# Steps of attention in pairs, four turn banks and one score bank, weight and value parts made later

### Which function is being tuned?

```python
def stick_breaking_attention(q, k, v):
    # A[t,s] = beta[t,s] * prod_{s<j<t} (1-beta[t,j]), s<t only
    for t0 in range(0, S, BLOCK):
        kend = t0 + BLOCK
        z = jnp.einsum('bthd,bshd->bhts', q[:, t0:kend], k[:, :kend]) * scale
        mask = s_idx < t_idx
        log_beta = jax.nn.log_sigmoid(z)
        log_rem = jnp.where(mask, jax.nn.log_sigmoid(-z), 0.0)
        after = lax.cumsum(log_rem, axis=3, reverse=True) - log_rem
        w = jnp.where(mask, jnp.exp(log_beta + after), 0.0)
        outs.append(jnp.einsum('bhts,bshd->bthd', w, v[:, :kend]))

def mixer_stick_breaking(h, w_in, w_out):
    q, k, v, g = jnp.split(h @ w_in, 4, axis=-1)
    return (stick_breaking_attention(q, k, v) * silu(g)) @ w_out

def reference(x, a_norm, a_w_in, a_w_out, ..., final_norm):
    x = x + mixer_stick_breaking(rmsnorm(x, a_norm[0]), a_w_in[0], a_w_out[0])
    return rmsnorm(x, final_norm)
```

### What was edited?

TensorE's and ScalarE's loops now take two steps an iteration; VectorE's and SyncE's still take one. TensorE turns the blocks of steps n + 2 and n + 3, runs three projection matmuls, the scores of step n + 10, the rest of the projections of both steps, both weighings, and then the scores of step n + 11. ScalarE takes both high parts, the first sigmoid, stores, value differences' and projections' high parts, the second sigmoid, and only then the weights' high parts and the rest. There are four turn banks (with four pairs of buffers for the parts) instead of three, one score bank instead of two, and one o_stage buffer instead of two. The weights' parts come two steps later, the value differences' low parts one step later.

```diff
-AT_RT = BASE + 56 * KB
+AT_RT = [(BASE + a * KB, BASE + b * KB) for a, b in ((56, 58), (60, 62), (64, 66), (82, 92))]
...
-LEAD_SCORES = 9
+LEAD_SCORES = 10
 LEAD_TURN = 2
 LEAD_SCAN = 6
-RU, RZ, RT, RO, RP = 3, 2, 3, 2, 2
+RU, RZ, RT, RO, RP = 3, 1, 4, 1, 2
+PAIR = 2
+FILL_FIRST = 3
...
-FILL_NUM, FILL_DEN = 677, 200
+FILL_NUM, FILL_DEN = 675, 200
...
-HI_W = {n + 5: t for n, t in LOAD_W.items()}
-LO_W = {n + 7: t for n, t in LOAD_W.items()}
+HI_W = {n + 7: t for n, t in LOAD_W.items()}
+LO_W = {n + 9: t for n, t in LOAD_W.items()}
...
-PAIR_LO = each_head((-10, -7, -3, 4))
+PAIR_LO = each_head((-9, -6, -2, 5))
...
-        row_ps = z_ps + t_ps[:2]
-        v_ps = p_ps + [t_ps[2], o_ps]
-        y_ps = [p_ps, z_ps, t_ps[:2], [t_ps[2], o_ps]]
+        row_ps = t_ps
+        v_ps = p_ps + [z_ps[0], o_ps]
+        y_ps = [p_ps, z_ps + t_ps[3:], t_ps[:2], [t_ps[2], o_ps]]
...
-                for n in range(-LEAD_SCORES, NS):
+                for n in range(-LEAD_SCORES, NS, PAIR):
+                    for m in range(n, n + PAIR):
+                        if inside(m + LEAD_TURN):
+                            if m + LEAD_TURN == 2:
+                                pe.wait_ge(s_vT, 1)
+                            turn(m + LEAD_TURN)
+                    begin, end = filled(n - 1), filled(n + PAIR - 1)
+                    middle = min(begin + FILL_FIRST, end)
+                    project(begin, middle)
                     if inside(n + LEAD_SCORES):
                         scores(n + LEAD_SCORES)
-                    if inside(n + LEAD_TURN):
-                        if n + LEAD_TURN == RT - 1:
-                            pe.wait_ge(s_vT, 1)
-                        turn(n + LEAD_TURN)
-                    project(filled(n - 1), filled(n))
-                    put_out(out_filled(n - 1), out_filled(n))
-                    if inside(n):
-                        weigh(n)
+                    project(middle, end)
+                    put_out(out_filled(n - 1), out_filled(n + PAIR - 1))
+                    for m in range(n, n + PAIR):
+                        if inside(m):
+                            weigh(m)
+                    if inside(n + 1 + LEAD_SCORES):
+                        scores(n + 1 + LEAD_SCORES)
...
-                for n in range(-LEAD_SCORES, LAST_PIECE_STEP + 1):
+                for n in range(-LEAD_SCORES, LAST_PIECE_STEP + 1, PAIR):
+                    pair = range(n, n + PAIR)
                     ended = chunk_end(n - 1) if inside(n - 1) else None
                     if ended is not None:
                         empty(ended)
+                    for m in pair:
+                        if inside(m + LEAD_TURN):
+                            hi(m + LEAD_TURN)
                     if inside(n + LEAD_SCORES):
                         stick(n + LEAD_SCORES)
                     if ended is not None:
                         store_o(ended)
-                    if inside(n + LEAD_TURN):
-                        hi(n + LEAD_TURN)
-                    for g in MADE_LOW.get(n - 1, []):
-                        store_made(g)
-                    for g in GROUPS_DONE.get(n, []):
-                        made_high(g)
-                    if n in HI_W:
-                        weight_hi(HI_W[n])
-                    if n in PAIR_HI:
-                        dv_hi(*PAIR_HI[n])
...
+                    for m in pair:
+                        for g in MADE_LOW.get(m - 1, []):
+                            store_made(g)
+                        if m in PAIR_HI:
+                            dv_hi(*PAIR_HI[m])
+                    for m in pair:
+                        for g in GROUPS_DONE.get(m, []):
+                            made_high(g)
+                    if inside(n + 1 + LEAD_SCORES):
+                        stick(n + 1 + LEAD_SCORES)
+                    for m in pair:
+                        if m in HI_W:
+                            weight_hi(HI_W[m])
...
```

More of the change, by code:

```diff
@@ L294, in all_stages @@
         u_t = [[place(nc, f"u{n}_{r}", [P, CH], F32, AT_U + 2 * KB * (CB * n + r)) for r in range(CB)] for n in range(RU)]
-        rt_hi = [place(nc, f"r_turned_hi{n}", [P, CH], F32R, AT_RT + 4 * KB * n) for n in range(RT)]
-        rt_lo = [place(nc, f"r_turned_lo{n}", [P, CH], F32R, AT_RT + 4 * KB * n + 2 * KB) for n in range(RT)]
+        rt_hi = [place(nc, f"r_turned_hi{n}", [P, CH], F32R, at[0]) for n, at in enumerate(AT_RT)]
+        rt_lo = [place(nc, f"r_turned_lo{n}", [P, CH], F32R, at[1]) for n, at in enumerate(AT_RT)]
         o_st = [place(nc, f"o_stage{n}", [P, CH], F32, AT_OST + 2 * KB * n) for n in range(RO)]
@@ L616, in _ @@
                         sp.wait_ge(s_gst, stores_through(GROUP_OF["g", LAST_G - 1, NC - 1]))
-                        for par in range(2):
-                            sp.wait_ge(s_oout[par], 32 * 2 * LAST_G * NC // 2)
+                        for par in range(RO):
+                            sp.wait_ge(s_oout[par], 32 * 2 * LAST_G * NC // RO)
                         load_group(0, slice(0, LAST_G), s_in[0])
@@ L1051, in _ @@
                         store_o(ended)
-                    if inside(n + LEAD_TURN):
-                        hi(n + LEAD_TURN)
-                    for g in MADE_LOW.get(n - 1, []):
-                        store_made(g)
-                    for g in GROUPS_DONE.get(n, []):
-                        made_high(g)
-                    if n in HI_W:
-                        weight_hi(HI_W[n])
-                    if n in PAIR_HI:
-                        dv_hi(*PAIR_HI[n])
[L1062 to L1067, removed]
+                    for m in pair:
[11 more added lines that the diff above has]
+                            weight_hi(HI_W[m])
+                        if m in SUM_AT:
+                            piece_start(SUM_AT[m])
+                        if m in GATE_AT:
+                            piece_high(GATE_AT[m])
+                        if m - 4 in WO_AT:
+                            out_weight_high(WO_AT[m - 4])
                 for t in range(1, TG):
```

### Where does the old version spend its time?

One profiled execution on the slowest core, in us unless ns is written; L12 is line 12 of the kernel. 1 busy time (PEld: TensorE's weight loads), 2 busy tenths in 40 slices (PEclk: granted clock), 3 DMA queues, 4 the chain that ended last, 5 costly groups with the idle time before them and its releaser, 6 DMA issues.

```text
span 1670.1 us, 23300 instructions
## 1 busy us (share of the span) xinstructions
PE 1647.5 (99%) x8600; PEld 1377.3 (82%) x8600; DVE 1351.8 (81%) x1885; ACT 906.1 (54%) x1779; POOL 224.3 (13%) x212
## 2 busy tenths in 40 slices
PE   8999999999999999999999999999999999999998
PEld 7888878888888888888888888888888888778786
DVE  5535379889898988989888998898988888956765
ACT  6635256655665565656565555566565656651122
POOL 0020012110111011101110211011201110008400
PEclk9999999999999999999999999999999999999999
DMA  9858534252524243334334351425243335398632
GB/s 316 266 166 285 175 119 147 81 152 67 155 77 132 80 136 106 97 101 127 113 90 121 95 145 58 145 77 145 76 126 107 114 95 163 124 357 269 228 140 107
DMA packets 164225, 237.09 MB, mean 142 GB/s; under 512 B 49936, under 2 KB 91920, under 8 KB 164112
## 3 DMA queue, kind: packets, MB, share of 16 engines
q1 hardware_dynamic: 94624, 160.03, 30.8%
q10 hardware_dynamic: 69488, 75.58, 15.2%
HBM read 155.78 MB, written 79.76 MB: 141 GB/s over the span
## 4 chain that ended last, share of the span: by engine, by line
PE 90%; DVE 3%; DMA 3%; issue 1%; ACT 1%; SPq 1%; POOL 0%; ACTq 0%; DVEq 0%
PE proj_ps L740 29%; PE turn_ps L767 14%; PE z_ps L758 7%; PE z_ps L757 7%; PE o_ps L782 7%; PE o_ps L781 7%; PE proj_ps L695 5%; PE o_ps L695 3%; PE turn_ps L695 3%; PE turn_ps L811 3%; PE proj_ps L811 2%; PE z_ps L811 2%; DMA wo_raw<-in_w_out 1%; DMA qk_lo_cols<-made_lo 1%; DVE o_part_hi L1187 1%
## 5 line engine op out<-in xcount | busy, mean ns | idle before, releaser
L933 ACT ACTIVATE u<-z_ps 128x512 f32<-128x512 f32 (+3 forms) x640 | 341.8, 534 | 410.3 <-PE z_ps L758 407.8
L1158 DVE TENSOR_TENSOR_SCAN u<-u,u 128x512 f32<-128x512 f32 x384 | 490.9, 1279 | 0.0
L1163 DVE TENSOR_TENSOR r_turned_lo<-turn_ps,r_turned_hi 128x512 fp32r<-128x512 f32 (+3 forms) x640 | 381.1, 596 | 105.6 <-ACT r_turned_hi L939 100.6
L939 ACT ACTIVATE r_turned_hi<-turn_ps 128x512 fp32r<-128x512 f32 (+3 forms) x640 | 340.1, 531 | 59.0 <-issue 46.2
L767 PE MATMUL turn_ps<-ident,u 128*128 128x128 f32 x2176 | 343.1, 273 | 0.0
L671 POOL TENSOR_SCALAR w_raw<-w_raw,a_norm_col 128x128 f32<-128x128 f32 x192 | 166.8, 889 | 1208.4 <-DMA w_raw<-in_w_qkg 1208.4
L740 PE MATMUL proj_ps<-hT_hi,w_hi 128*128 128x512 f32 x768 | 320.2, 417 | 0.0
L740 PE MATMUL proj_ps<-hT_lo,w_hi 128*128 128x512 f32 x768 | 319.9, 417 | 0.0
L740 PE MATMUL proj_ps<-hT_hi,w_lo 128*128 128x512 f32 x768 | 319.8, 416 | 0.0
L767 PEld LDWEIGHTS turn_ps<-ident,u 128*128 128x128 f32 x2176 | 267.8, 140 | 59.2 <-DVE u L1158 0.3
L781 PE MATMUL o_ps<-r_turned_hi,dv_head 128*128 128x512 f32 (+3 forms) x640 | 230.6, 360 | 5.1 <-ACT o_stage L945 2.0
(11 more groups left out here) (122 smaller groups left out, 1646.3 us busy)
## 6 DMA issues: line engine op xcount, KB each, us to landing
qk_hi_cols<-made_hi ACTq DMA_DIRECT2D x64, 256.0 KB, 2.5
qk_lo_cols<-made_lo ACTq DMA_DIRECT2D x64, 256.0 KB, 3.1
x_T<-in_xT SPq DMA_DIRECT2D x30, 512.0 KB, 6.1
w_raw<-in_w_qkg SPq DMA_DIRECT2D x24, 512.0 KB, 3.5
x_rows<-in_x SPq DMA_DIRECT2D x16, 512.0 KB, 4.7
v_rows<-v_stage ACTq DMA_DIRECT2D x32, 256.0 KB
v_here<-v_rows SPq DMA_DIRECT2D x64, 128.0 KB, 2.8
v_next<-v_rows SPq DMA_DIRECT2D x64, 128.0 KB, 3.2
```

The lines of the kernel that those rows point to most:

```text
L933: nc.scalar.activation(u_t[(m // CB) % RU][STEPS[m][3]][:, 0:w], z_ps[m % RZ][:, 0:w], ACT.Sigmoid, scale=-Z_SCALE).then_inc(s_u, 1)
L939: nc.scalar.activation(rt_hi[m % RT][:, 0:w], t_ps[m % RT][:, 0:w], ACT.Copy).then_inc(s_hi, 1)
L1158: nc.vector.tensor_tensor_scan(u, u, other, start, ALU.mult, op).then_inc(s_r, 1)
L1163: nc.vector.tensor_tensor(rt_lo[m % RT][:, 0:w], t_ps[m % RT][:, 0:w], as_f32(rt_hi[m % RT][:, 0:w]), ALU.subtract).then_inc(s_lo, 1)
```

### How long did it take before?

| | before |
|---|---|
| median of 3 runs | 1672.78 us (1670.83 to 1673.14) |
| the profiled execution | 1671.81 us, its span 1670.1 us, granted clock 0.998 |
| PE busy | 1647.5 us, 99% |
| PEld busy | 1377.3 us, 82% |
| DVE busy | 1351.8 us, 81% |
| ACT busy | 906.1 us, 54% |
| POOL busy | 224.3 us, 13% |

### What was expected?

The prediction took TensorE to bound the attention stage. It summed -4.5 (visible waits) - 4.5 (changes of group) + 1 (single score bank) = -8 us, forecasting 1665 us, range 1652 to 1678.

### Faster or slower?

New time over old: 1.0066, so slower.

| | before | after |
|---|---|---|
| median | 1670.83 us (1670.5 to 1673.14, 5 runs) | 1681.1 us (1680.4 to 1686.63, 5 runs) |
| the profiled execution, its span | 1671.81 us, 1670.1 us | 1686.63 us, 1684.9 us |
| DVE busy | 1351.8 us | 1338.4 us |
| ACT busy | 906.1 us | 894.9 us |

The ratio is 1.0066 (95% interval 1.0052 to 1.0080): the kernel became slower by 10 to 11 us, where 1665 us was forecast. The profiled execution of after is the slowest of its five, so sums read from its trace can be a little larger than those of the median.

The account below looks back on a forecast made before the run.

Parts of the forecast that it names:

- the change can only win what TensorE loses: Attention stage, 900 to 1200 us: TensorE busy without a gap, VectorE about 10% and ScalarE about 40% to spare; no size.
- The rival that was named: Score bank: queued ScalarE work makes TensorE wait 0.05 us in each of 320 pairs, 16 us, giving 1689 us; slower 0.16.
- the 1 us that the prediction's sum had for the bank: Single score bank: the sigmoid fits between scores unless ScalarE is late with a store or high part; 1 us lost.
- The gain at the changes of group: TensorE's seams: pairs have six changes of group where two steps had eight, 0.007 us each, winning 4.5 us.
- The gain at visible waits: TensorE's waits for low parts and o_stage, 230 to 1500 us: most of 6 us goes, winning 4 to 5 us.

### Why was the prediction wrong?

**The main cause.** The change puts ScalarE's high part of a weight tile behind the second sigmoid of a pair, and that sigmoid waits for the last scores TensorE makes in the pair. VectorE runs its own program order, with the low part of the same tile two steps later, and ahead of the low part of the turned block of the next step. When the high part falls on an even step, the low part falls on the first step of the very next pair, VectorE stands up to 4.1 us before it, and after it must still do 1.23 us of w_lo, 1.28 us of scan and 0.67 us of low part before TensorE can weigh the pair's second step. TensorE stalls 0.4 to 1.7 us each time: ten tiles on even steps, ten stalls, 12.2 us in the trace; twelve tiles on odd steps, no stall. (A step is one block of attention weights; TensorE and ScalarE take two an iteration, an even one and the odd one behind it.) Two edits, each alone, remove the loss: the weights' low parts one step later give 1667.2 us (0.9974 of the kernel before, 0.9963 to 0.9984), the weights' high parts ahead of the second sigmoid 1665.3 us (0.9967, 0.9953 to 0.9981), against 1.0066 (1.0052 to 1.0080) as changed. The difference of ratios, 0.9 to 1.0%, is 15 to 17 us. The ten stalls give nearly all of it: idle time is counted from the modelled end of a matmul, and from start to start each stall costs 0.26 to 0.29 us more than the idle time, against the same matmuls unstalled, so ten cost about 15 us; behind one of them the clock fell and cost another 1.7 us in this trace.

The Trainium skill states the rule underneath, in "PSUM — Partial Sum Buffer", section "Engine vs sequencer instructions": "ScalarE/VectorE/GpSimdE queues are strict FIFO." The trace agrees: for 4.05 us, while the scan and the low part stand behind w_lo in its order, VectorE does nothing at all.

**The step that failed: that the change can only win what TensorE loses, since VectorE and ScalarE have time to spare.** The prediction read 10% idle VectorE and 40% idle ScalarE in the middle of the attention that way, and with it put the new places of the weights' parts at nothing, without naming them. Spare time is an average; the wait that ends last was that of VectorE behind one high part, with 4 us in one piece where the average gives 0.2 us a step. The prediction priced delays of ScalarE's queue only through the score bank and TensorE's next scores. It did not follow the chain from TensorE's last scores over the second sigmoid, the weight's high part, its low part and the next low part back to TensorE.

**The rival that was named did not happen either.** The prediction's way to slower was TensorE waiting 0.05 us for the one score bank in each of 320 pairs, 16 us. In the trace after, TensorE's matmuls waited for the sigmoid 0.9 us in all between 230 and 1500 us, and 1.8 us where the attention begins (1.06 us at 213.23 and 0.77 us at 227.30), where they waited 1.2 us before. That is 1.5 us more in all than before, near the 1 us that the prediction's sum had for the bank. Even 1.05 us of extra work put ahead of the second sigmoid made the kernel faster.

**The gain at the changes of group is there, but its size was not isolated.** The prediction gave 4.5 us to having six changes between groups of matmuls in a pair instead of eight, 0.014 us a pair. A full pair takes 4.07 us from turn to turn in the trace after:

```profile
914.15 1.03 PE L769 MATMUL turn_ps<-ident,u 128*128 128x128 f32 x8
...
918.22 0.93 PE L769 MATMUL turn_ps<-ident,u 128*128 128x128 f32 x7
```

Two full steps of before, from the turn at 900.54 us, take 4.11 us for the same 14 matmuls and 8 transposes:

```profile
904.65 0.60 PE L767 MATMUL turn_ps<-ident,u 128*128 128x128 f32 x4
```

With one projection matmul more it is 4.32 us after against 2.29 + 2.06 = 4.35 before. So the full pairs, about a quarter of all, became 0.03 to 0.05 us shorter, two to three times what was priced; the others were not compared. With the weights' low parts one step later, the kernel is 0.26% below before, 4.3 us; with the high parts moved ahead instead, 0.33%, 5.5 us. Those are sums of all effects left, so their nearness to 4.5 us does not confirm the term, and no run changed the number of changes of group alone.

**The gain at visible waits was mis-sized.** The prediction took 4 to 5 us off TensorE's waits for low parts and o_stage, since a block is turned further ahead of its weighing. Those for o_stage did shrink, from 2.8 to 0.9 us. Those of the weight loads for the low parts grew from 4.7 to 23.1 us as changed, and are still 7.0 us with the weights' low parts one step later and 5.6 us with the high parts ahead. TensorE's matmuls themselves stood idle 5.1 us between the first and the last weighing before, 16.6 us as changed, and 3.5 and 3.3 us with the two edits: even there the term is under 2 us instead of 4 to 5. The order of TensorE gives VectorE about 1.5 us more for each block (turn to weighing takes 6.9 us instead of 5.5 for the blocks turned at 914.15 and 900.54 us), but at each of the ten stalls VectorE stands longer than that before w_lo, 2.6 to 4.1 us.

**The value differences' low parts** were not priced by the prediction. Put back one step on their own, they left the kernel at 1.0071 of before (1.0052 to 1.0090), so they neither cost nor win anything measurable. VectorE's wait for value rows fell from 17.6 to 7.5 us, and its wait for the high parts of value differences grew from 2.8 to 19.8 us.

### What carries over to other kernels?

When work is moved in one engine's program order, follow what each engine that consumes it has queued behind it, back to the busiest engine; idle share does not bound the cost. Where one engine's loop takes two steps an iteration and another's takes one, a fixed lag in steps is a different lag in time for even and odd steps, so check the worse parity, and look for stalls that only part of the tiles show. A reordering that measures slower may hide a gain: here one constant, or the order of two calls, turned 0.66% slower into 0.26 to 0.33% faster.

### What did the runs show of the hardware?

The granted clock fell behind some stalls and not behind others. After TensorE's wait that ended at 346.98 us (1.68 us, the longest of the ten), the windows of the trace after read:

```profile
346.00:347.00 1.00, 0.03 (x1) 0.03 (x1) 1.00 (x3) 0.00 (x0) 0.00 (x0) 1.00 0.88 199
347.00:348.00 1.00, 1.00 (x4) 0.91 (x5) 1.00 (x1) 0.00 (x0) 0.00 (x0) 0.71 0.95 356
348.00:349.00 1.00, 1.00 (x6) 0.80 (x5) 1.00 (x3) 0.46 (x1) 0.00 (x0) 0.50 0.53 152
349.00:350.00 1.00, 1.00 (x7) 1.00 (x5) 1.00 (x3) 0.73 (x2) 0.00 (x0) 0.50 0.11 29
350.00:351.00 1.00, 1.00 (x4) 0.82 (x4) 1.00 (x2) 0.60 (x1) 0.00 (x0) 0.59 0.67 207
351.00:352.00 1.00, 1.00 (x6) 0.79 (x5) 1.00 (x2) 0.24 (x1) 0.00 (x0) 1.00 0.59 180
```

The figure right behind POOL's is the clock: 0.50 is the lower level, 1.2 of 2.4 GHz. Over these microseconds it took away 0.29 + 0.50 + 0.50 + 0.41 = 1.7 us, as much as the stall itself. The same stall stands in the trace of the kernel with the value differences' low parts put back, and there the clock stayed at 1.00 from 344 to 352 us, so a short stall sometimes costs double and sometimes not. In the trace after the clock fell again behind TensorE's 2.26 us of idle time that ended at 1565.60 us:

```profile
1567.00:1568.00 1.00, 1.00 (x4) 0.71 (x4) 0.43 (x3) 0.44 (x3) 0.00 (x0) 0.50 1.10 349
```

Before, it fell at 1481 us behind 1.96 us of idle time; with the weights' low parts one step later, 2.50 us of idle time at 1484 us left it at 1.00.

A busy share of 100% also hid a difference. Before, and with the weights' low parts one step later, TensorE shows about 300 us busy in 300, yet it started 1649 or 1650 matmuls in the one and 1654 to 1661 in the other, since a matmul's modelled end (0.39 us after its start) lies beyond the next start (0.23 us). The Trainium skill warns of this in "Trainium Kernel Development and Optimization", section "Performance Expectations": matmul busy time is a bad measure of how close a kernel is to its limit. The counts here agree.
